# Selection matrix copied behind the first norms' roots, and key products ahead of the pooled slot

## The diff under test

GpSimd copies the selection matrix after the roots of the first two norms; TensorE's decay rows and ScalarE's first copies of the attention's turned queries and keys wait for that copy. In the mixers TensorE makes all six key products and turns them (`bt`) before the pooled slot, and the turn of level 0 (`inv0`) stands in the middle of that slot. VectorE copies the turned keys and queries (`KQ`) in the place of ScalarE, multiplies all six key products before it splits the pooled slot, and takes the forgetting attention's scaling, the pooled read and the forget gates into the first level. ScalarE copies `KT` ahead of the squares, writes the pooled slot's high part after them, and fills the identities before the forget gates' logarithm. GpSimd starts the pooled windows after the pooled read and no longer after level 0.

```diff
@@ -889,6 +889,7 @@
 
                     def decay_rows():
                         pe.wait_ge(*after("read", "cum", l))
+                        pe.wait_ge(*after("heads_selected"))
                         for b in range(3):
                             ps = open_side("grow", l, b)
                             for c in range(2):
@@ -924,14 +925,24 @@
                                            start=True, stop=True)
                         mm.then_inc(*cpe.mark("filled", "aq", l, b))
 
-                    def some_products():
-                        for b in range(4):
-                            key_products(b)
-
-                    features_out("pool", HT, "pool", l, midway=some_products)
-                    for b in (4, 5):
+                    for b in range(6):
                         key_products(b)
-
+                    for gi in range(2):
+                        pe.wait_ge(*after("read", "aq", l, 3 * gi + 2))
+                        ps = open_side("bt", l, gi)
+                        for i in range(3):
+                            mm = pe.transpose(ps[:, i * P:(i + 1) * P], AQ[:, 2 * (3 * gi + i) + 1, 0, :], ident)
+                        mm.then_inc(*cpe.mark("filled", "bt", l, gi))
+
+                    def level_turned():
+                        for gi in range(2):
+                            pe.wait_ge(*after("level", l, 0, gi))
+                            ps = open_bank("inv0", l, gi)
+                            for i in range(3):
+                                mm = pe.transpose(ps[:, i * P:(i + 1) * P], LT[:, 3 * gi + i, :], ident)
+                            mm.then_inc(*cpe.mark("filled", "inv0", l, gi))
+
+                    features_out("pool", HT, "pool", l, midway=level_turned)
                     pe.wait_ge(*after("fx_normed", l))
                     for b in range(3):
                         ps = open_side("fT", l, b)
@@ -941,12 +952,6 @@
                                                   FQ[:, t, (2 * b + c) * P:(2 * b + c + 1) * P], ident)
                         mm.then_inc(*cpe.mark("filled", "fT", l, b))
 
-                    for gi in range(2):
-                        pe.wait_ge(*after("read", "aq", l, 3 * gi + 2))
-                        ps = open_side("bt", l, gi)
-                        for i in range(3):
-                            mm = pe.transpose(ps[:, i * P:(i + 1) * P], AQ[:, 2 * (3 * gi + i) + 1, 0, :], ident)
-                        mm.then_inc(*cpe.mark("filled", "bt", l, gi))
                     forget_sums()
 
                     def scores2(h, ps):
@@ -963,12 +968,6 @@
                     u = AH + XH + NH * l
                     pe.wait_ge(*after("scores_read", u - 2))
                     scores2(0, SC_BANK[u % 2]).then_inc(*cpe.mark("scores", u))
-                    for gi in range(2):
-                        pe.wait_ge(*after("level", l, 0, gi))
-                        ps = open_bank("inv0", l, gi)
-                        for i in range(3):
-                            mm = pe.transpose(ps[:, i * P:(i + 1) * P], LT[:, 3 * gi + i, :], ident)
-                        mm.then_inc(*cpe.mark("filled", "inv0", l, gi))
 
                     def inverse_level(lev, opened):
                         for gi in range(2):
@@ -1500,6 +1499,7 @@
                     high(2)
                     for t in range(TT):
                         copy_out(XV[:, t, i * 512:(i + 1) * 512], psum("xv", i, t)[:, :], "xv", i, t)
+                act.wait_ge(*after("heads_selected"))
                 for b in range(4):
                     copy_out(QKT[:, 2 * b:2 * b + 2, :], two(psum("qkT", b)), "qkT", b)
                 attention(0, AH)
@@ -1611,8 +1611,6 @@
                     high(1)
                     conv_rows(4)
                     projected("fq", FQ[:, :, 0:HW], HW)
-                    for p in range(3):
-                        copy_out(KQ[:, p].rearrange("p a b c -> p (a b c)"), psum("kqT", l, p)[:, :], "kqT", l, p)
                     high(1)
                     for b in range(3):
                         act.wait_ge(*after("filled", "grow", l, b))
@@ -1625,15 +1623,15 @@
                     do(act.activation(DD[:, :, :], DD[:, :, :], ACT.Exp, scale=-1.0), "decay", l)
                     do(act.activation(SM[:, 9, 0:12], SM[:, 8, 0:12], ACT.Exp))
                     do(act.activation(SM[:, 10, 0:6], SM[:, 11, 0:6], ACT.Exp), "expg", l)
-                    high(1)
-                    do(act.activation(FXSQ[:, :, :], FQ[:, :, :], ACT.Square), "fx_sq", l)
                     for p in range(3):
                         copy_out(KT[:, p].rearrange("p a b -> p (a b)"), psum("kT", l, p)[:, 0:S], "kT", l, p)
+                    do(act.activation(FXSQ[:, :, :], FQ[:, :, :], ACT.Square), "fx_sq", l)
+                    high(1)
                     projected("fv", FV, HW + 6)
-                    softlog(1)
                     for dst in (DI, DIT):
                         do(act.activation(dst[:, :, :], ident.unsqueeze(1).broadcast_to([P, 12, P]), ACT.Copy),
                            "eye", l)
+                    softlog(1)
                     scores_scale = col("fx_qnorm_2", l)
                     copy_out(FT[:, 0:2, :], two(psum("fT", l, 0)), "fT", l, 0, scale=scores_scale)
                     act.wait_ge(*after("filled", "fT", l, 1))
@@ -1777,8 +1775,6 @@
                 do(pool.memset(PW[:, :, :, :], 0.0), "poolw_zero")
                 do(pool.memset(ROWS2[:, :, :].bitcast(F32), 0.0))
                 do(pool.memset(GP[:, :, :], 0.0), "rows_zero")
-                pool.wait_ge(select_in, 16)
-                do(pool.tensor_copy(SEL[:, :, :], SELF), "select")
                 pool.wait_ge(*cpool.last())
 
                 def power(n, need, *name, at=0):
@@ -1793,6 +1789,8 @@
 
                 for i in range(2):
                     power(2, ("ms", i), "rstd", i)
+                pool.wait_ge(select_in, 16)
+                do(pool.tensor_copy(SEL[:, :, :], SELF), "heads_selected")
                 for i in (2, 3):
                     deferred(i, "rs", i)
                 pool.wait_ge(wide_in, 16 * 5)
@@ -1807,7 +1805,7 @@
                     power(24, ("dn_ms", l), "dn_rstd", l, at=24)
                     power(24, ("fx_ms", l), "fx_rstd", l)
 
-                    pool.wait_ge(*after("inv", l, 0, 1))
+                    pool.wait_ge(*after("read", "pool", l))
                     do(pool.memset(XP[:, :, 0:16], 0.0))
                     do(pool.memset(SA[:, :, 0:16], 0.0))
                     do(pool.memset(SBf[:, :, 0:16], 0.0))
@@ -2271,9 +2269,13 @@
                     own(1)
                     do(dve.scalar_tensor_tensor(SM[:, 11, 0:6], SM[:, 8, 0:6], -1.0, ps[:, 16:22], ALU.mult, ALU.add),
                        "read", "cum", l)
+                    for p in range(3):
+                        dve.wait_ge(*after("filled", "kqT", l, p))
+                        do(dve.tensor_copy(KQ[:, p].rearrange("p a b c -> p (a b c)"), psum("kqT", l, p)[:, :]),
+                           "read", "kqT", l, p)
+                    low(1)
                     dve.wait_ge(*after("read", "dnT", l, 4))
                     do(dve.tensor_tensor(heads3(BV), heads3(QT3[:, :, 2 * HW:]), bb, ALU.mult), "bv", l)
-                    low(1)
                     dve.wait_ge(*after("decay", l))
                     do(dve.tensor_tensor(DD[:, :, :], DD[:, :, :], upper.unsqueeze(1).broadcast_to([P, 12, P]),
                                          ALU.mult))
@@ -2281,27 +2283,15 @@
                     do(dve.tensor_tensor(KDC.rearrange("p (h c) -> p h c", c=HD),
                                          QT3[:, 0, HW:2 * HW].rearrange("p (h c) -> p h c", c=HD),
                                          SM[:, 10, 0:6].unsqueeze(2).broadcast_to([P, NH, HD]), ALU.mult), "kdc", l)
-                    low(1)
+                    own(1)
                     head_squares("fx", FXSQ, 12, HD)
-
-                    def key_products(b):
+                    for b in range(6):
                         dve.wait_ge(*after("filled", "aq", l, b))
                         do(dve.tensor_tensor(AQ[:, 2 * b:2 * b + 2],
                                              psum("aq", l, b)[:, :].rearrange("p (a b c) -> p a b c", a=2, b=2),
                                              DD[:, 2 * b:2 * b + 2, :].unsqueeze(2).broadcast_to([P, 2, 2, P]),
                                              ALU.mult), "read", "aq", l, b)
-
-                    for b in range(4):
-                        key_products(b)
-                    gate_in(1)
-                    head_scale("fx", FQ, 1.0, 12)
-                    cdve.also("fx_normed", l)
-                    for b in (4, 5):
-                        key_products(b)
-                    dve.wait_ge(*after("filled", "pool", l))
-                    do(dve.tensor_tensor(XP[:, :, 16:], psum("pool", l)[:, :].rearrange("p (a b) -> p a b", a=2),
```

(12 more changed lines are left out.)

## What the kernel has to compute

```python
def rmsnorm(x, g):                     # the first thing computed: roots of x's mean squares
    xf = x.astype(jnp.float32)
    var = jnp.mean(xf * xf, axis=-1, keepdims=True)
    return (xf * lax.rsqrt(var + EPS) * g.astype(jnp.float32)).astype(x.dtype)
...
def chunk_gated_delta_rule(q, k, v, g, beta):      # DN_CHUNK = 64
    ...
    G = jnp.cumsum(g, axis=-1)
    diff = G[..., :, None] - G[..., None, :]
    decay = jnp.where(causal, jnp.exp(jnp.where(causal, diff, 0.0)), 0.0)
    kb = k * beta[..., None]
    a_mat = jnp.where(strict, jnp.einsum('bhnid,bhnjd->bhnij', kb, k) * decay, 0.0)
    eye = jnp.eye(C, dtype=q.dtype)
    rhs = jnp.concatenate([v * beta[..., None], kb * jnp.exp(G)[..., None]], axis=-1)
    uw = lax.linalg.triangular_solve(a_mat + eye, rhs, left_side=True, lower=True, unit_diagonal=True)
    ...
    qk = jnp.where(causal, jnp.einsum('bhnid,bhnjd->bhnij', q, k) * decay, 0.0)
...
def hybrid_mixer(h, ...):
    proj = h @ w_in                    # q, k, v, z, gates; forgetting q, k, v; pooled input pl_x
    o_dn = gated_deltanet(dn_q, dn_k, dn_v, dn_z, dn_a, dn_b, ...)
    o_fx = forgetting_attention(fx_q, fx_k, fx_v, fx_f, ...)
    o_pl = pool_mixer(pl_x, pool_w, pool_scale)
    return jnp.concatenate([o_dn, o_fx, o_pl], axis=-1) @ w_out
```

## The kernel as it stood

| | before |
|---|---|
| median of 3 executions | 1518.14 us (1516.08 to 1520.73) |
| the profiled execution: its time, its span | 1517.12 us, 1515.3 us |
| TensorE busy | 1409.5 us, 93% of the span |
| VectorE busy | 1084.6 us, 72% |
| ScalarE busy | 833.9 us, 55% |
| GpSimd busy | 57.6 us, 4% |
| DMA, mean over the span | 193 GB/s |
| first projection starts | 36.69 us |
| mixer of layer 0, from the end of the last token slot to the first inverse products | 539 to 562 us |
| the same in layer 1 | 909 to 933 us |

### Profiler output for the unedited kernel

How to read it: one execution, slowest core, us unless ns; L and a number is a source line. 1 busy time by engine, 2 the same in 40 slices (tenths; PEclk the granted TensorE clock), 3 DMA queues, 4 the chain that set the end, 5 groups by cost and what they waited for, 6 DMA issues and landing times.

```text
span 1515.3 us, 21877 instructions
## 1 busy us (share of the span) xinstructions
PE 1409.5 (93%) x8173; PEld 1229.3 (81%) x8173; DVE 1084.6 (72%) x1568; ACT 833.9 (55%) x1149; POOL 57.6 (4%) x58
## 2 busy tenths in 40 slices
PE   1998899999999989899999998987999999999997
PEld 1987488999988977799999997766888888888886
DVE  3489865665567867565555877747988988988986
ACT  2454354444336754353343574433877877887884
POOL 0000000000001121000000013010000000000000
PEclk9999699999999989999999998997999999999999
DMA  7445023455554510355555450024988988988983
GB/s 265 139 167 193 2 92 131 143 191 195 184 183 136 171 67 1 112 167 181 181 195 188 134 168 29 10 88 178 406 316 306 376 318 306 379 310 311 378 314 118
DMA packets 162962, 292.74 MB, mean 193 GB/s; under 512 B 6832, under 2 KB 78924, under 8 KB 162764
## 3 DMA queue, kind: packets, MB, share of 16 engines
q1 hardware_dynamic: 162336, 291.08, 54.9%
q10 hardware_dynamic: 556, 0.67, 0.1%
HBM read 290.69 MB, written 1.05 MB: 193 GB/s over the span
## 4 chain that ended last, share of the span: by engine, by line
PE 81%; DVE 12%; ACT 4%; issue 3%; POOL 1%; DVEq 0%; ACTq 0%; POOLq 0%
PE bank L529 23%; PE bank L531 22%; PE bank L530 22%; DVE weights_split L1865 3%; PE bank L1166 2%; DVE arena L2043 2%; PE bank L980 1%; PE bank L989 1%; PE bank L1239 1%; PE bank L995 1%; PE bank L663 1%; PE bank L643 1%; PE bank L1007 1%; PE bank L1216 1%; ACT weights_split L1392 1%
## 5 line engine op out<-in xcount | busy, mean ns | idle before, releaser
L1865 DVE TENSOR_TENSOR weights_split<-weights,weights_split 128x1024 fp32r<-128x1024 f32 (+4 forms) x266 | 304.3, 1186 | 194.9 <-ACT weights_split L1392 194.8
L1392 ACT ACTIVATE weights_split<-weights 128x1024 fp32r<-128x1024 f32 (+4 forms) x266 | 258.5, 1022 | 296.1 <-PE bank L531 295.7
L529 PE MATMUL bank<-features_split,weights_split 128*128 128x256 f32 x912 | 262.8, 288 | 15.4 <-DVE weights_split L1865 6.5
L530 PE MATMUL bank<-features_split,weights_split 128*128 128x256 f32 x912 | 260.6, 286 | 0.0
L531 PE MATMUL bank<-features_split,weights_split 128*128 128x256 f32 x912 | 260.4, 286 | 0.0
L529 PE MATMUL bank<-weights_split,features_split 128*128 128x512 f32 (+3 forms) x560 | 218.1, 390 | 12.5 <-DVE features_split L2424 4.6
L531 PE MATMUL bank<-weights_split,features_split 128*128 128x512 f32 (+3 forms) x560 | 214.5, 383 | 0.0
L530 PE MATMUL bank<-weights_split,features_split 128*128 128x512 f32 (+3 forms) x560 | 214.4, 383 | 0.0
L529 PEld LDWEIGHTS bank<-features_split,weights_split 128*128 128x128 f32 x912 | 177.4, 195 | 20.0 <-DVE weights_split L1865 8.2
L530 PEld LDWEIGHTS bank<-features_split,weights_split 128*128 128x128 f32 x912 | 177.5, 195 | 0.5
L531 PEld LDWEIGHTS bank<-features_split,weights_split 128*128 128x128 f32 x912 | 177.5, 195 | 0.0
(11 more groups left out here) (357 smaller groups left out, 2273.8 us busy)
## 6 DMA issues: line engine op xcount, KB each, us to landing
weights<-in_moe_gate_dram SPq DMA_DIRECT2D x26, 1024.0 KB, 7.1
weights<-in_moe_up_dram SPq DMA_DIRECT2D x24, 1024.0 KB, 6.9
weights<-in_moe_down_dram SPq DMA_DIRECT2D x24, 1024.0 KB, 7.1
weights<-in_w_in_dram SPq DMA_DIRECT2D x20, 1024.0 KB, 5.0
weights<-in_w_up_dram SPq DMA_DIRECT2D x16, 1024.0 KB, 5.1
weights<-in_w_down_dram SPq DMA_DIRECT2D x16, 1024.0 KB, 4.8
weights<-in_w_out_dram SPq DMA_DIRECT2D x12, 1024.0 KB, 4.9
weights<-in_ffn_gate_dram SPq DMA_DIRECT2D x11, 1024.0 KB, 5.1
```

The lines of the kernel that those rows point to most:

```text
L529: pe.matmul(ps, lhs(0), rhs(0), start=start, stop=False, skip_group_check=shared)
L530: pe.matmul(ps, lhs(0), rhs(1), start=False, stop=False, skip_group_check=shared)
L1392: do(act.activation(split_flat(j)[:, 0, part], raw_flat(j)[:, part], ACT.Copy), "hi", j, b)
L1865: do(dve.tensor_tensor(split_flat(j)[:, 1, part], raw_flat(j)[:, part], split_flat(j)[:, 0, part].bitcast(F32), ALU.subtract), "lo", j)
```

## Timing with the edit

Run time went down by 1.4%.

The changed kernel takes 1494.95 us (median of 4 executions, 1493.22 to 1499.36) and the kernel before, beside it, 1517.11 us (1514.61 to 1520.73): 22.2 us less, a ratio of 0.9857 with a 95% interval of 0.9825 to 0.9888.

What follows compares the result with a forecast made beforehand. TensorE, busy for 93% of the span, was taken as the bound, so only removed waits of it count: 1518.1 - 12 (start) - 4 (two mixers) = 1502 us, with a range of 1497 to 1507.

Steps and rivals of the forecast that it cites:

- The start: Up to the first projection: GpSimd's first root runs at 12.3 us, not 24.57, so the projection starts 12 us earlier.
- TensorE would not run out of weights: After the early start: the fourth weight slot is asked for only some 13 us after TensorE's start, so no starving.
- The pooled slot: In each mixer: VectorE splits it only after six products of 0.62 us, so it starts about 4.5 us later.
- The copies on VectorE: In the mixers: the key and query copies on VectorE can hold the decay rows by 0.7 us.
- The mixers' worth: Both mixers: level 0's turn hides in the pooled slot, inverse levels begin some 2 us sooner; 2 us off each, 4 in all.

## Looking back

### Why the time fell by more than was forecast

**The cause.** Two things, which add up. The first norm's root no longer waits in GpSimd's queue for the load of a matrix that is needed 500 us later: with that move alone the kernel took 1507.02 us instead of 1519.43, 12.4 us less (ratio 0.9921, 0.9896 to 0.9947). And the mixers' new order lets TensorE stand idle less ahead of the first inverse level, so that it works there at the higher granted clock: with the mixers' part alone the time fell to 0.9937 of before (0.9917 to 0.9956), 9.6 us. That the idle time matters mostly through the clock is shown by a kernel that kept the old order and filled three of TensorE's waits in each mixer with 38 useless products: that alone took 8.1 us off (1509.14 us instead of 1517.25, ratio 0.9939, 0.9909 to 0.9969), with the granted clock at 0.98 and 1.00 in the two mixers of its trace instead of 0.93 and 0.92. The new order ends where the filled old one does: its mixers took 99.64 and 98.16 us at clocks of 0.95 and 0.97, those of the filled old order 99.34 and 97.89; how much it would save at an equal clock no run shows.

**The start: right.** The prediction took 12 us off, by the root at 24.57 us that could run at 12.3. It ran at 11.79, and the first projection moved from 36.69 to 23.92 us (24.18 with the start alone); 0.6 us of that is chance, as the mean square itself, ahead of all that was changed, came at 11.47 us in this trace instead of 12.08. It also said that TensorE would not run out of weights after the early start, since the fourth slot is asked for late: between 30 and 125 us the trace after shows no wait for a weight slot, and 11.5 us of the lead are still there at 88 us.

**The pooled slot: right.** It was to start about 4.5 us later, with about as much work drawn ahead of it. From the first turned block to the slot's first product it was 14.2 us before and 19.4 after, 5.2 more; the wait in front of it fell from 2.6 to 1.7 us.

**The copies on VectorE: right.** They were to hold the decay rows by 0.7 us; these took 1.60 us instead of 0.95.

**The mixers' worth: the step that failed.** The prediction let a gain count only where a wait of TensorE goes, and took 2 us off per mixer, 4 in all, for an inverse that begins sooner; that the new order makes the inverse begin sooner was right. It began 3.0 and 3.7 us sooner, and the pass behind its first product fell from 8.58 and 9.38 us to 6.74 and 6.75, a term that was not in the sum at all. The mixers lost 3.3 and 6.3 us in the trace, 9.6 together, not 2 and 2. The term was mis-sized because every duration was read off the trace as if it stayed when the waits went. But TensorE's busy time in that pass fell too, for the same products, from 8.26 and 8.74 us to 6.51 in both. In layer 0 the twelve products at its head took 2.90 us before, behind a wait of 1.0 us and others, at a granted clock of 0.50 (1.2 GHz), and 1.60 us after, at 1.00 (2.4 GHz); the pass as a whole had a mean of 0.77 and 0.73 before and 1.00 after. The page of the profile before had a hint: its row of granted clocks shows 8 tenths in place of 9 in the two slices that hold these stretches, and the windows gave 0.82 from 539 to 566 us and 0.76 from 910 to 938.

The Trainium skill, on its page "TensorE: Matmul & The Clock Gate", section "Terms", puts the penalty at the throttled time times the share of the clock that is missing in it. A mean clock over a stretch holds both factors, so by the clock of these rows the penalty would be 0.23 x 8.58 = 2.0 us and 0.27 x 9.38 = 2.5 us, an estimate from that rule; the two passes got shorter by 1.8 and 2.6 us, so the trace agrees. The same estimate over the whole mixers gives 7.2 and 8.4 us before and 5.0 and 2.9 after, so some 7.6 of their 9.6 us would be the clock. The same page, in "What's actually happening", says that "the default state is throttled, and activity releases the throttle"; the filled waits, which added nothing but activity, held the clock of that stretch at 1.00 and made the kernel faster, so the second half agrees here; no run here shows what the default state is.

**The chance part.** The two traces differ by 24.1 us, the medians by 22.2. In the trace 3.8 us of the difference lie in the first attention of block one, 59.97 us before and 56.13 after, in code that the change leaves as it is (a wait of ScalarE that it adds ahead of that code was met at 67 us, long before). A second trace of the changed kernel gave 60.83 us there, so this is no effect of the change. That execution took 1498.19 us: of five executions of the changed kernel two lie in the predicted range and three below it, so by how much the forecast missed is in part chance too. The range of the prediction, 10 us wide, left no room for such swings beside an uncertain mixer term.

**What stays open.** With the mixers' part alone one of the two passes was still long (8.66 us at 0.73), while the full change had four short passes in two traces, though in one of them the lower clock fell ahead of the pass (33.24 us to the first inverse product instead of 32.08); what decides it between executions was not settled. The filled old order took 1504.4 to 1505.1 us in three executions and 1509.1 to 1514.0 in four, and its clocks by stage are known from a trace of the first group alone. That the changed order with its remaining waits filled would gain once more was not tried.

### What to carry to other kernels

A wait at the head of an in-order queue holds all that stands behind it: look at what each engine waits for before its first piece of work on the critical path, and move whatever is used late behind it. Where a stage is made of short products and short waits, read the granted clock of that stage with the waits; a wait that goes can take some of the slow clock behind it along, so the forecast needs two terms, and filling the waits with useless products is a cheap test of the second. And before a few microseconds in one trace are put down to a change, compare the stages that the change did not touch.

### What the runs showed of the hardware

TensorE's extra products paid for themselves: 76 products of 256 columns, put into waits of 1.1 to 2.6 us, made the kernel 8.1 us faster (1509.14 us instead of 1517.25). In the first attention, code that is the same in all seven traces but for one wait that is long met took from 56.13 us (mean clock 0.88) to 62.37 us (0.73), with no order by kernel: 56.13 and 60.83 are two executions of the same one.
